# A macaron decoder layer on one core: a fifth summed pair in every other up chunk

## The diff under test

Odd chunks now have five summed pairs, (1, 2, 4, 5, 6), and even chunks four, (1, 2, 4, 6); before, all had (1, 3, 5, 6). The high and low parts of the weight sums have two buffers each in the up part, used in turn. Where the two slabs of a pair lie side by side (six pairs of eight), one subtraction of 128x2048 makes both low parts. The scaling of the up half by a norm factor moves from VectorE to ScalarE (two more copies in `gate_silu`), so that VectorE multiplies once. The copy of the hidden tiles out of PSUM moves two conversions back on ScalarE. The buffers of two of the deep slabs and of the second `wsum_hi` lie over the gain vector `gpost`, whose load moves behind the up part.

```diff
-SEVEN = (1, 3, 5, 6)
+UP_SEVEN = ((1, 2, 4, 6), (1, 2, 4, 5, 6))
+SEVEN = tuple(sorted({*UP_SEVEN[0], *UP_SEVEN[1]}))
...
+        up_wsum_hi = [wsum_hi, sb("wsum_hi2", [P, 3, CW], f32r, over=o_gpost)[0]]
...
-        wsum_lo, _ = sb("wsum_lo", [P, 3, CW], f32r)
-        raw_deep, _ = sb("raw_deep", [P, DEEP - RING, SK * CW])
+        up_wsum_lo = [sb(f"wsum_lo{i}", [P, 3, CW], f32r)[0] for i in range(2)]
+        raw_deep, _ = sb("raw_deep", [P, 2, SK * CW])
+        raw_last = [sb("raw6", [P, SK * CW])[0], sb("raw7", [P, SK * CW], over=o_gpost + 4 * 3 * CW)[0]]
...
+        def up_buffer(group, i):
+            return (i + 1 - group) % 2
...
                     for t in range(TT):
-                        ins = nc.scalar.activation(comb[:, C11 + t, :], comb[:, C11 + t, :], ACT.Silu, scale=stat[:, RSTD + t:RSTD + t + 1])
+                        nc.scalar.activation(comb[:, C11 + t, :], comb[:, C11 + t, :], ACT.Silu, scale=stat[:, RSTD + t:RSTD + t + 1])
+                    for t in range(TT):
+                        ins = nc.scalar.activation(comb[:, C12 + t, :], comb[:, C12 + t, :], ACT.Copy, scale=stat[:, RSTD + t:RSTD + t + 1])
...
-                    if not opens:
-                        act.wait_ge(wsum_used, seven)
-                    nc.scalar.activation(wsum_hi[:], wsum[:], ACT.Copy).then_inc(wsumhi_ready, 1)
+                    if i == 0:
+                        if f or not first:
+                            act.wait_ge(wsum_used, seven)
+                    elif i > 1 or not first:
+                        act.wait_ge(wsum_used, seven - 1)
+                    nc.scalar.activation(up_wsum_hi[up_buffer(group, i)][:], wsum[:], ACT.Copy).then_inc(wsumhi_ready, 1)
...
+            def lo_pair(j, ready):
+                dve.wait_ge(hi_ready, ready)
+                s = j % RING
+                src = raw[:, s:s + 2, :] if j % DEEP < RING else raw_deep[:, s:s + 2, :]
+                nc.vector.tensor_tensor(wlo[:, s:s + 2, :], src, whi[:, s:s + 2, :], ALU.subtract).then_inc(lo_ready, 2)
...
-                        if q == SEVEN[0] and not first:
+                        if q == pairs[0] and not first:
                             combine_last(c - 1, 1 - group, n0)
-                        for j in 2 * q, 2 * q + 1:
-                            lo(j, n0 + j + 1, deep=True)
+                        if q % RING < RING - 1:
+                            lo_pair(2 * q, n0 + 2 * q + 2)
+                        else:
+                            for j in 2 * q, 2 * q + 1:
+                                lo(j, n0 + j + 1, deep=True)
                         if q == 6 and not first:
                             hidden(c - 1)
-                        if q in SEVEN:
-                            weight_sums_lo(seven)
+                        if q in pairs:
+                            buf = up_buffer(group, pairs.index(q))
+                            weight_sums_lo(seven, up_wsum_lo[buf], up_wsum_hi[buf])
```

More of the change, by code:

```diff
@@ L97 @@
 CONVERT = {0: (0,), 1: (1,), 2: (2,), 3: (3, 4), 4: (5,), 5: (6,), 6: (7,), 7: (8,), 8: (9,), 10: (10,)}
-SEVENS = len(SEVEN) * SUMMED + len(SEVEN_OF[0]) + len(SEVEN_OF[1])
+UP_SEVENS = (len(UP_SEVEN[0]) + len(UP_SEVEN[1])) * SUMMED // 2
+SEVENS = UP_SEVENS + len(SEVEN_OF[0]) + len(SEVEN_OF[1])
 ASUMS = len(SEVEN) + len(DOWN_SEVEN)
@@ L184, in build @@
         asum, _ = sb("asum", [P, len(SEVEN), 4, P], over=o_asum_lo)
-        afull, _ = sb("afull", [P, TT, 2, P])
-        wsum_lo, _ = sb("wsum_lo", [P, 3, CW], f32r)
-        raw_deep, _ = sb("raw_deep", [P, DEEP - RING, SK * CW])
+        afull, _ = sb("afull", [P, TT, 2, P], over=o_bgate)
+        up_wsum_lo = [sb(f"wsum_lo{i}", [P, 3, CW], f32r)[0] for i in range(2)]
+        raw_deep, _ = sb("raw_deep", [P, 2, SK * CW])
+        raw_last = [sb("raw6", [P, SK * CW])[0], sb("raw7", [P, SK * CW], over=o_gpost + 4 * 3 * CW)[0]]
+        assert all(q % RING != RING - 1 for q in SEVEN)
         assert at[0] <= o_hlo, at[0]
@@ L326, in build, with up_before, seven_before @@
         LEFT = [FFN_LEFT, MIX_FREED, [n + m for n, m in zip(MIX_FREED, FFN_LEFT)]]
-        def seven_before(f, c, i=0):
-            return (SEVENS + len(OUT_SEVEN)) * f + len(SEVEN) * (c - 1) + i
+        def up_before(k, group, numbers):
+            return numbers[1] * k + numbers[0] * (k if group else k - 1)
+        def seven_before(f, k, group, i=0):
+            return (SEVENS + len(OUT_SEVEN)) * f + up_before(k, group, [len(pairs) for pairs in UP_SEVEN]) + i
         def down_seven(f, half, i=0):
-            return (SEVENS + len(OUT_SEVEN)) * f + len(SEVEN) * SUMMED + len(DOWN_SEVEN) * half + i
+            return (SEVENS + len(OUT_SEVEN)) * f + UP_SEVENS + len(DOWN_SEVEN) * half + i
         def combined_count(f, c, n):
@@ L340, in summed_chunks, with added @@
         def summed_chunks(loop, one):
-            one(1, 1)
+            one(1, 1, 0)
             with loop(1, SUMMED // 2) as k:
[L344 to L353, removed]
+                one(2 * k, 0, k)
+                one(2 * k + 1, 1, k)
+            one(SUMMED, 0, SUMMED // 2)
+        def added(f, k, group, q):
+            i = q % RING
+            numbers = [sum(n % RING == i for n in pairs) for pairs in UP_SEVEN]
+            so_far = sum(n % RING == i for n in UP_SEVEN[group] if n <= q)
+            return pair_added[i], 16 * (sum(numbers) * SUMMED // 2 * f + up_before(k, group, numbers) + so_far)
         def raw_slot(j, deep):
             s = j % DEEP if deep else j % RING
+            if s >= RING + 2:
+                return raw_last[s - RING - 2], raw_full[s]
             return (raw[:, s, :] if s < RING else raw_deep[:, s - RING, :]), raw_full[s]
+        def up_buffer(group, i):
+            return (i + 1 - group) % 2
         def loads_in_up(f, c, j):
@@ L417, in up, with summed @@
                             sp.wait_ge(mm_done, base)
+                        if f and j == DEEP - 1:
+                            for buf in range(2):
+                                sp.wait_ge(acc_free[buf], MIX_FREED[buf])
                         load(j, w[:, k:k + SK, bass.ts(it, CW)], done, deep=True)
-                def summed(c, group):
+                def summed(c, group, k):
                     for j in range(UP_SLABS):
@@ L491, in pair_sums, with one @@
             def pair_sums(f):
-                def one(c, group):
-                    for q in SEVEN:
+                def one(c, group, k):
+                    for q in UP_SEVEN[group]:
                         slab, full = raw_slot(2 * q + 1, True)
@@ L497, in one @@
                         pool.dma_start(slab[:, 0:CW], rows(w_up[f][1])[:, 2 * q + 1, bass.ts(c, CW)],
-                                       accum_op=ALU.add).then_inc(added(f, c, q)[0], 16)
+                                       accum_op=ALU.add).then_inc(added(f, k, group, q)[0], 16)
                 summed_chunks(pool.Fori, one)
+                pool.wait_ge(mm_done, ffn_base[f] + UP_CHUNKS * UP_SLABS)
             pair_sums(0)
@@ L556, in _ @@
             root(6, rpost[1])
-            for buf in range(2):
-                pool.wait_ge(acc_free[buf], MIX_FREED[buf])
-            load_gpost(f2_post)
             root(7, rstd)
             pair_sums(1)
+            load_gpost(f2_post)
             root(8, rpost[0])
@@ L709, in hidden_copy, with weight_sums_hi, summed @@
                     nc.scalar.activation(h_f[:, bass.ds(KB * c, KB), :], spare_blocks(group), ACT.Copy).then_inc(hf_ready, 1)
-                def weight_sums_hi(seven, opens):
+                def weight_sums_hi(c, group, k, i):
+                    seven, first = seven_before(f, k, group, i), isinstance(c, int) and c == 1
                     act.wait_ge(wsum_ready, 4 * seven + 4)
-                    if not opens:
-                        act.wait_ge(wsum_used, seven)
-                    nc.scalar.activation(wsum_hi[:], wsum[:], ACT.Copy).then_inc(wsumhi_ready, 1)
-                def summed(c, group):
+                    if i == 0:
[4 more added lines that the diff above has]
+                    nc.scalar.activation(up_wsum_hi[up_buffer(group, i)][:], wsum[:], ACT.Copy).then_inc(wsumhi_ready, 1)
+                def summed(c, group, k):
                     first = isinstance(c, int) and c == 1
@@ L724, in summed @@
                     for q in range(UP_SLABS // 2):
-                        seven = seven_before(f, c, SEVEN.index(q)) if q in SEVEN else None
+                        pairs = UP_SEVEN[group]
+                        seven = seven_before(f, k, group, pairs.index(q)) if q in pairs else None
                         hi_at(2 * q)
-                        if q in SEVEN:
-                            act.wait_ge(*added(f, c, q))
+                        if q == 1 and not first:
+                            hidden_copy(c - 2, group)
+                        if q in pairs:
+                            act.wait_ge(*added(f, k, group, q))
                         hi_at(2 * q + 1)
```

(47 more changed lines are left out.)

## The program it belongs to

```python
D_MODEL, SEQ, D_FF = 2048, 256, 5632

def swiglu(x, wg, wu, wd):
    return (jax.nn.silu(x @ wg) * (x @ wu)) @ wd

f = swiglu(rmsnorm(h, ffn1_pre_g[l]), ffn1_wg[l], ffn1_wu[l], ffn1_wd[l])
h = h + FFN_RES_WEIGHT * rmsnorm(f, ffn1_post_g[l])
...
f = swiglu(rmsnorm(h, ffn2_pre_g[l]), ffn2_wg[l], ffn2_wu[l], ffn2_wd[l])
return h + FFN_RES_WEIGHT * rmsnorm(f, ffn2_post_g[l])
```

## Where the time went without the edit

| | |
|---|---|
| time, median of 3 runs | 2064.98 us |
| the profiled execution's own time | 2066.93 us |
| its span in the trace | 2065.3 us |
| TensorE busy | 2051.3 us (99%), 9238 matmuls |
| VectorE busy | 1761.8 us (85%), 2039 instructions |
| ScalarE busy | 1163.3 us (56%), 1292 instructions |
| chain that ended last | TensorE 93%, VectorE 4%, DMA 1%, issue 1% |
| TensorE clock granted | 1.00 from 30 us to 800 us |

### One profiled run, no edit

The page is one execution under the profiler, slowest core; times in us unless marked ns, Lnnn a source line. Parts: engine busy times, 40 slices in busy tenths (PEclk is TensorE's granted clock), DMA queues, the critical chain, the costliest instruction groups (busy, mean ns, idle before and its releaser), DMA issues.

```text
span 2065.3 us, 26384 instructions
## 1 busy us (share of the span) xinstructions
PE 2051.3 (99%) x9238; PEld 1694.5 (82%) x9238; DVE 1761.8 (85%) x2039; ACT 1163.3 (56%) x1292; POOL 97.2 (5%) x134
## 2 busy tenths in 40 slices
PE   9999999999999999999999999999999999999998
PEld 7888888888888788888788888888888888888886
DVE  6999899989888858998687566878999899989897
ACT  6565665556555554444466444565656566666463
POOL 0010001000000000100000000000000000000000
PEclk9999999999999999999999999999999999999999
DMA  9777777765666666776555666567777777846664
GB/s 332 228 233 228 225 215 237 235 203 177 196 198 204 187 186 192 203 207 184 172 170 180 184 191 213 185 229 227 227 230 240 216 225 226 237 141 205 199 207 163
DMA packets 223516, 430.49 MB, mean 208 GB/s; under 512 B 16393, under 2 KB 16657, under 8 KB 223040
## 3 DMA queue, kind: packets, MB, share of 16 engines
q1 hardware_dynamic: 209904, 401.26, 60.6%
q0 software_dynamic: 13376, 27.98, 7.5%
q10 hardware_dynamic: 144, 0.04, 0.0%
HBM read 427.12 MB, written 2.11 MB: 208 GB/s over the span
## 4 chain that ended last, share of the span: by engine, by line
PE 93%; DVE 4%; DMA 1%; issue 1%; ACT 0%; SPq 0%; POOL 0%; DVEq 0%; ACTq 0%; POOLq 0%
PE banks L1772 91%; PE banks L1822 2%; DVE wlo L1079 2%; DMA raw<-in_ffn_wd_dram 1%; DMA raw<-in_ffn_wg_dram 0%; DVE res L1134 0%; DVE wsum L1270 0%; DVE h_lo L1390 0%; DVE wsum L1285 0%; DVE raw L1283 0%; DVE act_lo L1147 0%; DVE down_wsum_lo L1306 0%; ACT act_hi L599 0%; DVE nat L1262 0%; DVE comb L1323 0%
## 5 line engine op out<-in xcount | busy, mean ns | idle before, releaser
L584 ACT ACTIVATE whi<-raw 128x1024 fp32r<-128x1024 f32 x579 | 597.8, 1051 | 435.3 <-PE banks L1772 337.5
L1079 DVE TENSOR_TENSOR wlo<-raw,whi 128x1024 fp32r<-128x1024 f32 x580 | 690.3, 1216 | 152.5 <-ACT whi L584 150.1
L1772 PE MATMUL banks<-whi,act_hi 128*128 128x512 f32 x1568 | 507.8, 395 | 1.3 <-DVE wlo L1079 0.7
L1772 PE MATMUL banks<-whi,act_lo 128*128 128x512 f32 x1568 | 498.3, 389 | 0.0
L1772 PE MATMUL banks<-wlo,act_hi 128*128 128x512 f32 x1568 | 485.2, 389 | 0.0
L1772 PEld LDWEIGHTS banks<-whi,act_lo 128*128 128x128 f32 x1568 | 294.3, 188 | 62.2
L1772 PEld LDWEIGHTS banks<-wlo,act_hi 128*128 128x128 f32 x1568 | 294.2, 188 | 61.6 <-DVE wlo L1079 0.5
L1772 PEld LDWEIGHTS banks<-whi,act_hi 128*128 128x128 f32 x1568 | 291.1, 188 | 63.1 <-issue 4.7
L584 ACT ACTIVATE whi<-raw_deep 128x1024 fp32r<-128x1024 f32 x176 | 183.5, 1056 | 73.7 <-PE banks L1772 71.1
L1079 DVE TENSOR_TENSOR wlo<-raw_deep,whi 128x1024 fp32r<-128x1024 f32 x176 | 207.7, 1219 | 7.1 <-ACT whi L584 6.9
L716 ACT ACTIVATE wsum_hi<-wsum 128x1536 fp32r<-128x1536 f32 x80 | 119.0, 1488 | 149.6 <-PE banks L1772 88.0
(11 more groups left out here) (305 smaller groups left out, 2354.8 us busy)
## 6 DMA issues: line engine op xcount, KB each, us to landing
raw<-in_ffn_wd_dram SPq DMA_DIRECT2D x176, 512.0 KB, 4.8
raw<-in_w_in_dram SPq DMA_DIRECT2D x160, 512.0 KB, 3.7
raw<-in_ffn_wg_dram SPq DMA_DIRECT2D x88, 512.0 KB, 4.3
raw_deep<-in_ffn_wg_dram SPq DMA_DIRECT2D x88, 512.0 KB, 4.0
raw<-in_ffn_wu_dram SPq DMA_DIRECT2D x88, 512.0 KB, 5.4
raw_deep<-in_ffn_wu_dram SPq DMA_DIRECT2D x88, 512.0 KB, 5.4
raw<-in_w_out_dram SPq DMA_DIRECT2D x32, 512.0 KB, 4.3
raw<-in_ffn_wu_dram POOLq DMA_DIRECT2D x40, 256.0 KB, 5.6
```

The source lines that it names most:

```text
L584: nc.scalar.activation(whi[:, j % RING, 0:kts * width], src[:, 0:kts * width], ACT.Copy).then_inc(hi_ready, 1)
L1079: nc.vector.tensor_tensor(wlo[:, j % RING, 0:n], raw_slot(j, deep)[0][:, 0:n], whi[:, j % RING, 0:n], ALU.subtract).then_inc(lo_ready, 1)
L1772: return nc.tensor.matmul(o, a, b, **kw)
```

## Timing with the edit

New time over old: 1.0178, so slower.

The changed kernel takes 2102.3 us (median of 6 runs, 2101.32 to 2102.8) against 2065.01 us: a ratio of 1.0178, 95% interval 1.0167 to 1.0189, so 37.3 us slower. TensorE does less: its records fall from 9238 to 9208, three matmuls for each of the ten pairs that are summed now. It also waits more.

A forecast was written before the change was run, and what follows sets the result against it. It took TensorE to bound the up chunks: 20 stalls of some 0.95 us at pair 2 lose 19 us, minus 6.8 us of saved matmuls, about 12 us more, or 2077 us, lowered to 2075 us, range 2062 to 2082.

The forecast's parts named there:

- The loss it named: Pair 2 right behind pair 1, every chunk: TensorE waits for VectorE's sums, some 0.95 us a chunk, 19 us lost.
- its sum: Whole kernel: 19 us lost at pair 2 minus 6.8 us of saved matmuls, about 12 us more, or 2077 us.
- The removed matmuls, 6.8 us: Fifth summed pair in odd chunks: three matmuls fewer, 0.68 us, ten times, 6.8 us gained, all on the path.
- The stall at pair 2: Sums of pair 2 ready at 189.1 us, needed by TensorE at 188.15: some 0.95 us in each of 20 chunks.
- the gap ahead of the sums of pair 2: VectorE, before the sums of pair 2: some 0.15 us to wait for the preceding low part.
- The joined subtractions: VectorE, low parts up to pair 2: joining returns little, 0.2 us, because neighbouring instructions already overlap.
- the step that failed: Final sum over the up chunks: 19 us lost, minus 6.8 us saved, about 12 us more, or 2077 us.
- a lead of a few tenths in each step: Steps of the pair 2 sum: such a lead would shrink the stall, so 2077 us was lowered to 2075.
- the saved matmuls alone: Rival at pair 2: VectorE a microsecond earlier, buffers absorb the rest, 2058.5 us; chance 0.16 for faster by over 0.2%.

## Afterwards

### Why the prediction was wrong

It forecast a slower kernel, rightly, and 2075 us with a range up to 2082; the time was 2102.3 us. The loss it named is the main cause of the outcome. But its sum had that loss too small, took the fifth pair for a gain where it is a loss, and left out the copies on ScalarE.

The main cause: the second summed pair of each chunk stands right behind the first, so VectorE must make its sums at the one place in the chunk where it has no lead. With four summed pairs in every chunk and all else of the change kept, the kernel took 2098.7 us with the pairs (1, 2, 4, 6) and 2073.7 us with (1, 4, 5, 6): 24.9 of the 37.3 us hang on where that pair stands. The prediction's reason, that VectorE comes into each chunk tied to the end of the last summed pair of the chunk before and so can't gain on TensorE, is what the timeline shows: at the end of an even chunk it idles 2.4 us for ScalarE's copies, and 17 us later TensorE waits for it.

The removed matmuls, 6.8 us: right as work (30 fewer records, three for each of ten pairs), wrong as a gain. With the fifth pair left out of the odd chunks the kernel was faster, 2098.7 us, so the pair cost 3.6 us net. The prediction counted its 6.8 us as "all of it on the path". In odd chunks VectorE's work no longer fits: TensorE waits for it at pair 6 as well (5.9 us in all, with the small delays right behind each wait), and a chunk whose matmuls and transposes take about 41.0 us lasted 43.0 us. Ahead of chunk 1 VectorE makes activation sums for five pairs in place of four, and TensorE waits 2.1 us there that it did not wait in the run with four pairs. This held when the stall at pair 2 was taken away by making the first low part of pair 2 ahead of its sums: there the fifth pair cost 10.7 us.

The stall at pair 2, sized at 0.95 us a chunk and 19 us in all: the timeline shows 1.1 to 1.8 us and 0.12 us right behind it, 28.8 us in all. The sum had nothing for the delay behind a wait. For the gap ahead of the sums of pair 2 it had 0.15 us, and the trace shows 0.3 to 0.7 us in most chunks. In that gap the trace has a register computation of 0.135 us, for the wait that stands ahead of the sums; in the last chunk of each block, which stands outside the loop and has no such computation, the gap is 0.17 us. No run tested it. The joined subtractions gave back 0.13 us in place of 0.2. They also make the stall: the sum went, as the joined form must, by the end of both low parts, but TensorE asks for the first slab's low part alone, and gets it 1.1 us later when both are made in one instruction. With single subtractions throughout, the kernel took 2089.0 us, 13.3 us less; this overlaps with the 24.9 us, since it shortens the same stall.

What the sum put at nothing: the two scaled copies on ScalarE, 1.3 us a chunk, which stand ahead of weight conversions. At the start of each down part they made TensorE wait; with only these last copies taken off ScalarE, the kernel took 2097.4 us, 4.9 us less, of which the traces show 3.5 us at that place. In the other chunks they hid behind the stall at pair 2: when VectorE made the first low part of pair 2 ahead of its sums (four pairs a chunk), only 13.2 us came back, and a wait of 0.39 us came up at pair 5 for conversions behind the copies. With the copies off ScalarE too, the kernel took 2069.8 us, another 12.2 us without those of the down part. The order and those waits together, 25.4 us, are about the 24.9 us of pair 2.

So the step that failed is "19 us lost. Minus 6.8 us leaves about 12 us more, or 2077 us". Its first term measured 28.8 us, 9.8 us more. Its second measured 3.6 us of loss in place of 6.8 us of gain, 10.4 us more. A third, the copies ahead of the down part, was left out and measured 4.9 us. Together that is 25.1 us, about as far as 2102.3 lies above 2077; that it fits so closely is partly chance, since 2.1 us lost at pair 1 are not in it and 1.4 of the 4.9 us were not found at the down part. Going down from there to 2075, for a lead of a few tenths in each step, was the wrong way: the steps came later than summed. (For the saved matmuls alone, 2064.98 less 6.8 gives 2058.2 us, not 2058.5.)

By the runs, one change at a time: 24.9 us for pair 2, 3.6 us for the fifth pair, and 8.5 us for all the rest (2073.7 against 2065.2 us). In the trace of the run without pair 2 that rest is 3.5 us at the start of the down parts, 2.1 us at pair 1 and 3.3 us at pair 6, where matmuls start a little late; what delays these two was not tested apart.

### What to carry to other kernels

Before work is put on an engine that has idle time on average, look for the place in the loop where it has no lead, and lay the new work elsewhere: the same number of summed pairs cost 24.9 us more with one of them right behind the point where each chunk waits for the chunk before. One instruction in place of two hands over its first half later, so join only where the reader is known to come later than the second half. And when a stall is found, look at the slack of the next waits too: taking the first away gave back about half (13.2 of 24.9 us), since the next stood right behind it.

### What the runs showed of the hardware

Joining two subtractions saves far less VectorE time than the two durations suggest. One of 128x1024 lasts 1.219 us and one of 128x2048 2.285 us, so two should cost 0.15 us more; but back to back the next instruction starts 2.27 us behind the start of two singles (180.93 to 183.20 us in the kernel before) and 2.20 us behind that of a joined one (185.24 to 187.44 us after), each time the low part of the sums: 0.07 us. The Trainium skill's page "VectorE: DVE Perf Modes", in the section on the TRN2 errata, has it that a fixed latency is exposed between instructions, so that a single large tile pays it once and many small tiles each pay it. The durations here agree with that, but the starts show that about half of it overlaps.

A wait of TensorE can cost more than itself. At the start of the first block's down part of the changed kernel it waited 1.47 us for a high part, and a little later, from 496.9 to 500.3 us, matmuls came 0.43 us apart in place of 0.227 us:

```profile
495.52 0.70 PE L1805 MATMUL banks<-whi,h_hi 128*128 128x512 f32 x2 [1.47 <-ACT whi L601]
...
498.62 1.05 PE L1805 MATMUL banks<-whi,h_lo 128*128 128x512 f32 x2
499.47 1.05 PE L1805 MATMUL banks<-wlo,h_hi 128*128 128x512 f32 x2
```

The windows of TensorE in that run (window, its length, busy us and count, granted clock, DMA share, GB/s):

```profile
485.00:493.00 8.00, 8.00 (x37) 1.00 0.92 353
495.50:501.00 5.50, 5.29 (x15) 0.69 0.48 124
```

The granted clock was 1.00 before the wait and 0.69 on average behind it, a mix of 2.4 and 1.2 GHz. A wait of 1.48 us at the same place in the second block, and one of 1.65 us at pair 2 of its second summed chunk, had no such stretch behind them, nor had the same wait in the first block of the runs with single subtractions (1.48 us) and with five pairs in the other order (1.47 us): so the length of the wait alone does not settle it. What the stretch costs can be read there: with it the way from the last transposes of the up part to the first of the down part took 26.46 us, with the same wait and without it 25.07 us, 1.4 us less. The Trainium skill's page "TensorE: Matmul & The Clock Gate", in its part on the clock gate, has just these two rates, 1.2 and 2.4 GHz; the trace agrees, by 0.43 against 0.227 us.
